# Rows of 40 stored in two pieces, gate bias as rows, and window copies issued earlier in a hybrid attention step

**Profile.** One profiled execution on the slowest core, in us unless ns is written; L12 is line 12 of the kernel. 1 busy time (PEld: TensorE's weight loads), 2 busy tenths in 40 slices (PEclk: granted clock), 3 DMA queues, 4 the chain that ended last, 5 costly groups with the idle time before them and its releaser, 6 DMA issues.

```text
span 959.5 us, 10598 instructions; the slowest of 8 cores (950.8 to 959.5 us)
## 1 busy us (share of the span) xinstructions
PE 713.6 (74%) x4514; PEld 321.3 (33%) x4514; DVE 204.1 (21%) x290; ACT 172.7 (18%) x278; POOL 109.8 (11%) x128
## 2 busy tenths in 40 slices
PE   2789988999999988974876577766666666666654
PEld 0124766667757666641211121111111111111110
DVE  3741422334244322210110211111110001000001
ACT  0422312223232321210311211100000000000010
POOL 2640030006100221000311000000000000000000
PEclk9799999899999999987999899999999999999999
DMA  9999999999999999998999999999999999999995
GB/s 266 327 331 308 293 289 288 295 307 320 293 322 322 324 335 319 336 331 270 336 338 323 337 333 342 335 333 344 339 335 337 340 336 333 342 336 337 335 339 193
DMA packets 49292, 307.02 MB, mean 320 GB/s; under 512 B 7223, under 2 KB 7463, under 8 KB 16487
## 3 DMA queue, kind: packets, MB, share of 16 engines
q1 hardware_dynamic: 38526, 270.59, 85.2%
q0 software_dynamic: 8160, 24.84, 8.7%
q10 hardware_dynamic: 2560, 10.91, 3.5%
HBM read 297.89 MB, written 12.63 MB: 324 GB/s over the span
## 4 chain that ended last, share of the span: by engine, by line
DMA 64%; PE 29%; DVE 2%; ACT 2%; issue 1%; SPq 1%; DVEq 0%; ACTq 0%
DMA raw<-in_w 54%; PE ps L890 10%; PE ps L875 4%; PE ps L877 3%; PE ps L876 3%; DMA kv<-in_cache_fox_v,idx 3%; DMA nat<-in_b_gate 3%; DMA x_ctx<-in_x_ctx 2%; DMA gates<-in_b_gate 2%; PE ps L993 1%; PE ps L895 1%; DVE sums_ctx L1561 1%; SPq L642 1%; PE ps L997 1%; PE ps L1091 1%
## 5 line engine op out<-in xcount | busy, mean ns | idle before, releaser
L890 PE MATMUL ps<-raw,m_st 128*40 128x512 f32 x832 | 201.5, 607 | 105.9 <-DMA raw<-in_w 101.0
L890 PE MATMUL ps<-raw,h_own 128*40 128x512 f32 x544 | 140.8, 646 | 34.7 <-DMA raw<-in_w 15.1
L890 PEld LDWEIGHTS ps<-raw,m_st 128*40 128x40 f32 x832 | 45.6, 117 | 252.0 <-DMA raw<-in_w 131.9
L890 PE MATMUL ps<-raw,hid_st 128*40 128x512 f32 x352 | 85.8, 609 | 49.6 <-DMA raw<-in_w 49.6
L875 PE MATMUL ps<-h_ctx_hi,hi 128*128 128x264 f32 x384 | 112.0, 292 | 0.0
L877 PE MATMUL ps<-h_ctx_hi,lo 128*128 128x264 f32 x384 | 109.5, 285 | 0.0
L876 PE MATMUL ps<-h_ctx_lo,hi 128*128 128x264 f32 x384 | 109.4, 285 | 0.0
L1535 DVE TENSOR_TENSOR lo<-raw,hi 128x1024 fp32r<-128x1024 f32 x48 | 56.6, 1221 | 82.8 <-ACT hi L1230 82.8
L875 PEld LDWEIGHTS ps<-h_ctx_hi,hi 128*128 128x128 f32 x384 | 72.8, 190 | 4.0 <-issue 4.0
L876 PEld LDWEIGHTS ps<-h_ctx_lo,hi 128*128 128x128 f32 x384 | 73.0, 190 | 0.0
L877 PEld LDWEIGHTS ps<-h_ctx_hi,lo 128*128 128x128 f32 x384 | 72.7, 189 | 0.0
(11 more groups left out here) (294 smaller groups left out, 550.8 us busy)
## 6 DMA issues: line engine op xcount, KB each, us to landing
raw<-in_w SPq DMA_DIRECT2D x252, 1024.0 KB, 32.3
kv<-in_win_k POOLq DMA_DIRECT2D x6, 512.0 KB, 11.0
kv<-in_win_v POOLq DMA_DIRECT2D x6, 512.0 KB, 14.1
out_win_k<-kv ACTq DMA_DIRECT2D x6, 448.0 KB, 8.0
out_win_v<-kv ACTq DMA_DIRECT2D x6, 448.0 KB, 12.6
x_ctx<-in_x_ctx SPq DMA_DIRECT2D x1, 2112.0 KB, 21.4
out_win_k<-in_win_k ACTq DMA_DIRECT2D x4, 512.0 KB, 9.8
out_win_v<-in_win_v ACTq DMA_DIRECT2D x4, 512.0 KB, 10.2
```

What stands on the lines that cost most here:

```text
L890: ins = mm(ps[LO * i:LO * i + N, b_, :], st[:, k, :], w[:, 2 * u + i, :], start=k < k0 + 2, stop=k >= k1 - 2)
```

**Starting point.**

- median of 3 runs: 961.86 us
- profiled execution, its own time: 961.36 us
- span of its slowest core (of 950.8 to 959.5 us): 959.5 us
- TensorE matmuls busy: 713.6 us (74%)
- VectorE, ScalarE, GpSimd busy: 204.1, 172.7, 109.8 us
- bytes moved by the core's DMA engines: 307.02 MB, mean 320 GB/s
- chain that ended last: DMA 64%, TensorE 29%

**Task.**

```python
proj = h @ w_in                          # q, k, v of two attention branches, and forget logits
o_fox, o_dil = forgetting_attention(...), dilated_attention(...)   # with paged and window caches
gates = sigmoid(h @ w_gate + b_gate)     # 4096 columns; b_gate is one row
g_fox, g_dil = split(gates, 2)
m = (g_fox * (o_fox @ w_o_fox) + g_dil * (o_dil @ w_o_dil)) @ w_out
x = x + rmsnorm(m, g_post_mix)
y = x + rmsnorm(swiglu(rmsnorm(x, g_pre_ffn), w_gate_up, w_down), g_post_ffn)
# also returned: the new k and v rows, and the window caches moved on by the 8 new tokens:
k_all = concatenate([win_k, k_new], axis=1)
out_win_k = k_all[:, -win_k.shape[1]:]
```

**Patch.** Three things are done. The eight window copies are issued in ScalarE's program with slabs 3 to 10 in place of 14 to 35. Every transfer of 40 rows that SyncE issues for new rows, gate sums and the output y is cut into one of rows 0 to 31 and one of rows 32 to 39, and the counts of the semaphores are doubled. The gate bias is no longer loaded 40 times over into the result's buffer: its 4096 numbers are loaded once, at slab 20, into two partitions of a new tile `brow`, and TensorE adds each panel's 512 to the panel's sum by one matmul with a row of ones; VectorE's second addition goes.

```diff
+ROWS = (slice(0, OWN), slice(OWN, N))
...
-COPY_AT = {14 + 3 * n: n for n in range(len(COPIES))}
+COPY_AT = {3 + n: n for n in range(len(COPIES))}
...
+    for j in range(8):
+
+        JOBS[BEGIN["gate", j]].append(("gbias", j))
...
+        brow = sb("brow", [P, 5 * W], F32, Q0 + 7040)
...
-                    sp.dma_start(out, nat[:, n % 2, :]).then_inc(nat_out[n % 2], 16)
+                    for r in ROWS:
+                        sp.dma_start(out[r], nat[r, n % 2, :]).then_inc(nat_out[n % 2], 16)
...
-            def gate_bias(p):
...
-                bias = I["b_gate"][:, W * j:W * j + W].partition_broadcast(N).rearrange("p o n -> p (o n)")
-                sp.dma_start(nat[:, n % 2, :], bias).then_inc(bias_ld, 16)
...
-                if s in to_bias:
-                    gate_bias(to_bias[s])
+                if s == 20:
+                    sp.dma_start(brow[64:65, :], I["b_gate"][:, 0:5 * W]).then_inc(bias_ld, 16)
+                    sp.dma_start(brow[96:97, 0:3 * W], I["b_gate"][:, 5 * W:]).then_inc(bias_ld, 16)
...
-                if s == END["dv", 0] + 6:
-
-                    sp.wait_ge(half_done, done(END["dv", 0]))
-                    last = slice(SUMS * W, 2 * DM)
-                    sp.dma_start(gates[:, last], I["b_gate"][:, last].partition_broadcast(N).rearrange("p o n -> p (o n)")).then_inc(late_ld[0], 16)
...
-                sp.dma_start(O["y_own"][:, W * j:W * j + W], h2[:, W * j:W * j + W]).then_inc(y_out, 16)
...
+                for r in ROWS:
+                    sp.dma_start(O["y_own"][r, W * j:W * j + W], h2[r, W * j:W * j + W]).then_inc(y_out, 16)
...
+            def gate_bias(j):
+
+                pe.wait_ge(bias_ld, 32)
+                row, c = (64, W * j) if j < 5 else (96, W * (j - 5))
+                mm(ps[0:N, bank(PI["gate", j]), :], ones[row:row + 1, 0:N], brow[row:row + 1, c:c + W], start=False, stop=False,
+                   skip_group_check=True)
...
-                    link(dve.tensor_tensor(now, now, tmp[0:N, :], ALU.add))
-                    dve.tensor_tensor(now, now, here, ALU.add).then_inc(nat_done, 1)
```

More of the change, by code:

```diff
@@ L575, in rows_stored @@
         def rows_stored(eng):
-            eng.wait_ge(own_out, 16 * sum(p not in NAT and p not in CTXK for p in KV))
-            eng.wait_ge(key_out, 16 * len(CTXK))
+            eng.wait_ge(own_out, 32 * sum(p not in NAT and p not in CTXK for p in KV))
+            eng.wait_ge(key_out, 32 * len(CTXK))
         def heads_free(eng, p):
@@ L607, in store @@
                     if p in CTXK:
-                        sp.dma_start(O["kv_own"][in_order(p, KV)], k_own[:]).then_inc(key_out, 16)
-                    else:
-                        sp.dma_start(O["kv_own"][in_order(p, KV)], v_own[:, h * HD:h * HD + W]).then_inc(own_out, 16)
+                        for r in ROWS:
+                            sp.dma_start(O["kv_own"][in_order(p, KV)][r], k_own[r]).then_inc(key_out, 16)
+                    else:
+                        for r in ROWS:
+                            sp.dma_start(O["kv_own"][in_order(p, KV)][r], v_own[r, h * HD:h * HD + W]).then_inc(own_out, 16)
                 elif p in NAT:
@@ L644, in _ @@
             to_store = {p: END[PANELS[p]] + (11 if p in CTX else 8) for p in KV + GATES}
-            to_bias = {END[PANELS[p]] + 3: p for p in GATES}
             for s in range(SLABS):
@@ L660, in _ @@
                         store(p)
-                if s == END["dv", 0] + 6:
-                    sp.wait_ge(half_done, done(END["dv", 0]))
-                    last = slice(SUMS * W, 2 * DM)
-                    sp.dma_start(gates[:, last], I["b_gate"][:, last].partition_broadcast(N).rearrange("p o n -> p (o n)")).then_inc(late_ld[0], 16)
                 if s == S_Y + 2:
                     for n in range(2):
-                        sp.wait_ge(nat_out[n], 16 * stored_before(len(NAT) + (len(NAT) + n) % 2))
-                    sp.dma_start(gates[:, 0:SUMS * W], gates_d[:, 0:SUMS * W]).then_inc(gate_ld, 16)
+                        sp.wait_ge(nat_out[n], 32 * stored_before(len(NAT) + (len(NAT) + n) % 2))
+                    for r in ROWS:
+                        sp.dma_start(gates[r, 0:SUMS * W], gates_d[r, 0:SUMS * W]).then_inc(gate_ld, 16)
                 if s == S_Y + 4:
@@ L673, in _ @@
                 if s == S_OUT + 9:
-                    for rows in (slice(0, OWN), slice(OWN, N)):
+                    for rows in ROWS:
                         sp.dma_start(x_own[rows], I["x_own"][rows]).then_inc(late_ld[1], 16)
@@ L677, in _ @@
                 sp.wait_ge(fin_d, 2 + j)
-                sp.dma_start(O["y_own"][:, W * j:W * j + W], h2[:, W * j:W * j + W]).then_inc(y_out, 16)
-            sp.wait_ge(y_out, 64)
+                for r in ROWS:
+                    sp.dma_start(O["y_own"][r, W * j:W * j + W], h2[r, W * j:W * j + W]).then_inc(y_out, 16)
+            sp.wait_ge(y_out, 128)
             rows_stored(sp)
@@ L1209, in _ @@
                        "fnew": fox_new, "fprob": fox_prob, "dnew": dil_new, "dprob": dil_prob, "vunit": values, "pscore": prompt_scores,
-                       "pturn": prompt_turn, "pv": prompt_values, "mturn": merged_turn, "hturn": hidden_turn, "mid": mid, "spread": spread_norm}
+                       "pturn": prompt_turn, "pv": prompt_values, "mturn": merged_turn, "hturn": hidden_turn, "mid": mid, "spread": spread_norm, "gbias": gate_bias}
             for s in range(SLABS):
@@ L1365, in own_rows @@
                     if p != CTXK[0]:
-                        act.wait_ge(key_out, 16 * CTXK.index(p))
+                        act.wait_ge(key_out, 32 * CTXK.index(p))
                     out = k_own[:]
@@ L1457, in all_gates @@
             def all_gates(_n):
-                act.wait_ge(gate_ld, 16)
+                act.wait_ge(gate_ld, 32)
                 act.wait_ge(nat_done, PI["gate", 7] + 1)
@@ L1666, in panel @@
                 here = ps[0:N, bank(p), :]
[L1667 to L1674, removed]
-                    link(dve.tensor_tensor(now, now, tmp[0:N, :], ALU.add))
-                    dve.tensor_tensor(now, now, here, ALU.add).then_inc(nat_done, 1)
-                    return
-                if p in QK:
+                if p in NAT:
                     n = in_order(p, NAT)
@@ L1683, in panel @@
                     if stored_before(n):
-                        dve.wait_ge(nat_out[n % 2], 16 * stored_before(n))
+                        dve.wait_ge(nat_out[n % 2], 32 * stored_before(n))
                     out = nat[:, n % 2, :]
+                elif kind == "gate":
+                    out = gates[:, W * j:W * j + W]
                 elif p in KV:
```

**Predicted.** The prediction took the kernel as bound by transfers, with TensorE close behind. Gains of 2.0 + 4.6 + 1 = 7.6 us took 961.9 to 954.3 us; it predicted 954.5 us, range 948 to 961.

**After the run.** Slower: a run takes 1.1% more time than it did.

The changed kernel is slower: 973.41 us median of 19 runs against 960.84 us of the old one beside it; the ratio of undisturbed runs is 1.011, 95% interval 1.0088 to 1.0132, some 10.5 us. In some executions the cores of one or two pairs of a die run at a lower clock and end 5 to 40 us later than the others; the ratios leave the worst of these executions out (the median of 973.41 does not), and where an experiment has almost no others, the undisturbed cores (granted clock over 0.95) are compared.

The account below looks back on a forecast made before the run.

Parts of the forecast that it names:

- gate bias as rows: Eight gate panels' bias loaded as 16 KB of rows, not 40 times over: 6.6 us gained, from fewer bytes and a wait removed.
- 40-row transfers cut in two: Same bytes in 32 and 8 rows, perhaps spread more evenly over the engines, recovering part of idle time: 1 us.
- the move of the window copies: Eight copies moved from stretches like 96 to 120 us to 48 to 72 us, both full: counted as 0.
- A transfer that only changes its place, between two stretches that are both full, pays nothing.: Kernel bound by transfers: only bytes taken away and stretches where the DMA engines idle can pay; a move gains 0.
- The prediction priced the copies by the bytes in the DMA rows: Eight window copies are 4.2 MB, some 13 us of transfer at 323 GB/s.
- The way to the other side: Copies starve TensorE in the first 100 us, later stages can't win it back: about 967 us; slower by over 1%: 0.07.
- The 2.0 us for the bytes: Gate bias panels read 40 times over become 16 KB of rows, saving about 0.65 MB, 2.0 us.
- The new matmul: One more matmul per gate panel on TensorE: a few tenths of a us, eight times, little of it on the path.
- the 4.6 us of idle DMA time: Last bias load, waited for 18.24 us, fills the slab slots and idles engines (share 0.81); removing the wait saves 4.6 us.

**Why the prediction was wrong.**

It said 954.5 us, a gain of some 7.6 us from two parts, the gate bias as rows and the 40-row transfers cut in two, with 0 for the move of the window copies. The kernel lost some 10.5 us, and the move of the copies is what cost it.

- "A transfer that only changes its place, between two stretches that are both full, pays nothing." This is the step that failed, and it is the main cause of the outcome. The old kernel with nothing but the eight DRAM-to-DRAM copies moved to slabs 3 to 10 was 1.013 times as slow [1.0096, 1.0164], 969.5 to 972.4 us; the changed kernel with nothing but the copies put back at slabs 14 to 35 was 960.2 us, ratio 1.0018.
- A share of 1.00 in both places hid that they differ. At 36 to 96 us and after 490 us the DMA engines had no idle time to give (share 1.00), and every copy is paid in full. In the stage of the slabs that all 256 tokens need (the shared stage), up to about slab 80, TensorE is nearly the limit: without the copies it worked 301.95 of 312 us at 96 to 408 us, and the DMA engines, at a share of 0.96, idled some 12 us. Copies spread over that stage use about half of that slack (share 0.98) and cost about 2 us each (960.2 us against 944.6 us without copies, 15.6 us for eight) in place of 3. Moved ahead of it they cost 26 us (971 us), and the slack is left unused: the changed kernel has a share of 0.95 in the same 312 us, 16 us idle, with TensorE at 302. On the mean of the cores the copies delayed the first slab of that stage by 27.0 us, the way from there to the output projection took as long as without copies (385.0 and 385.5 us), and the end came 26.9 us later. Copies put late, in the feed-forward, cost no less than early ones: with all eight at slabs 124 to 131 the kernel took 970.2 us, 1.015 times the old kernel beside it.
- The size was wrong too. The prediction priced the copies by the bytes in the DMA rows, 4.2 MB and 13 us. Wherever the transfers set the pace they cost 3.0 to 3.3 us each, some 25 us: at 36 to 84 us the changed kernel moved 11.46 MB on core 1, without copies it was 15.86 MB, a loss of 4.4 MB although the copies' 4.19 are counted in. The view counts a copied byte once; memory reads and writes it. With the second count the two runs move 326 and 330 GB/s. The same count gives 340 GB/s for copies spaced over the feed-forward, where the run without copies moved 341. The old kernel's own rows had shown it: 294 GB/s at a share of 1.01 where copies ran at 96 to 120 us, 338 with the second count. That the memory is the part that runs full is argued from these sums. The Trainium skill, HBM Reference, "Specifications (TRN2)", gives a core about 358 GB/s as its share of the memory; the cores moved 339 to 342 GB/s at 510 to 600 us in the run without copies, which stays under it, and so does the sum of both directions under copies, 326 at 36 to 84 us.
- The way to the other side that the prediction named, at 7 in 100, came true in direction: the copies starved TensorE early (36.4 us busy of 36 to 96, 53.8 without), and the first slab of the shared stage was converted at 114.8 us in place of 90.5. That its 967 us was near the 971 measured is in part luck. It took 13 us for the early copies and nothing for what they had cost at their old place; measured are 26 and 15.6 us, and the difference is 10.5. And it took that from 954.3 us, with gains of 7.6 us that did not come.
- A rival is that the copies cost because they stand close together, and not because of where they stand. For the place: late and 20 us apart, the stage of the output projection and feed-forward still took 344.9 us against 320.7 without copies, 3.0 us for each copy, and eight in a burst there cost 3 us more. Early, each copy delayed the shared stage by 3.2 or 3.3 us, spaced or in a burst. In the middle the rival is not excluded: with a burst at slabs 24 to 31 the undisturbed cores ended 7.6 us after those of the old kernel beside them, and the way from the first slab of the shared stage to the output projection took 402.4 us on the mean, against 396.1 with copies spaced three slabs apart and 385.5 with none. The share there was 0.96, so the slack stayed unused. One undisturbed execution is little for this; it stays open how much closeness costs there.
- Gate bias as rows, predicted 6.6 us: it measured 955.98 us against 959.18 us alone, ratio 0.9979, 2 to 3 us. The 2.0 us for the bytes were counted rightly (0.64 MB fewer moved). Both waits for bias loads in the chain, 24.6 and 18.2 us, did go, and y, the product with the attention outputs, began 7.8 us earlier on the mean of the cores (446.4 us, 454.2 before). But the output projection began only 1.3 us earlier (486.2 and 487.5): while TensorE of the old kernel stood waiting, the transfers ran ahead of it, and it then waited less for slabs (7.0 us in y on core 1, against 14.0 with the bias rows alone). The mis-sized terms are two. The new matmul was put at a few tenths of a us, of which little lies on the path; it took 0.98 us for each of eight panels, and six of the eight stand in the chain, 5.9 us, in a stage in which TensorE is nearly the limit. And the 4.6 us of idle DMA time were not saved on balance: at 408 to 490 us the engines idled 2.8 us less, at 96 to 408 us 4.7 us more. That the matmul is what made the second is argued from the chain, not tried.
- Splitting the 40-row transfers into 32 and 8, predicted 1 us: with it 960.2 us, without it 956.0 us, both beside an old kernel of 959.2 us. Nothing is gained, and up to 4 us may be lost, with ratios whose intervals just touch. The Trainium skill, DMA: Bandwidth & Descriptors, "Rules for kernel authors", advises against two transfers to disjoint halves of the partitions, as both use the same engines; that nothing was gained here agrees. In the profiled executions the cores ended at 951.5 us on the mean with the split and 951.4 without, but 10.6 us apart in place of 4.0, so most of the 4 us is the spread of the cores; why they spread stays open.

**What to carry to other kernels.**

Price a DRAM-to-DRAM copy at twice its bytes, and spread such copies over a stretch where compute is the limit and the DMA engines have slack, even if their share there reads 0.99 with the copies in it: remove the copies once and look which stretch then idles. Read the rate beside the share: 294 GB/s at a share of 1.01 was the sign here. A stage of compute that follows a starved one hands the whole delay on. And a wait of one engine is worth only the idle time that it makes on the engine that binds, counted over the whole kernel: what idles less at one place can idle more at another. Compare a time with that of the old kernel beside it only, which differed by 8 us between groups of runs here.

**What the runs showed of the hardware that was not expected.**

- A copy of 0.52 MB from DRAM to DRAM slowed a core by 3.0 to 3.3 us wherever transfers set the pace, with all eight cores copying; at 333 GB/s its bytes once are 1.6 us. In the changed kernel at 36 to 84 us both the copies' packets (4.19 MB in 38.6% of 48 us, 18.5 us, 226 GB/s) and the slabs' beside them (5.76 MB in 22.3 us, 258 GB/s, against 333 without copies) were slower, while the share stayed near 1. The share of busy DMA engines does not show how fast they are.
- Adding one row by a matmul over a single partition (1 x 40 by 1 x 512, f32, two instructions) took 0.98 us a panel on TensorE, while the eight matmul instructions of a whole slab, four blocks of 128 x 512, took 1.85 us in the same chain.
